# Adding the attention bias on VectorE instead of by TensorE products

**Profile.** How to read it: one execution, slowest core, us unless ns; L and a number is a source line. 1 busy time by engine, 2 the same in 40 slices (tenths; PEclk the granted TensorE clock), 3 DMA queues, 4 the chain that set the end, 5 groups by cost and what they waited for, 6 DMA issues and landing times.

```text
span 3615.8 us, 61501 instructions
## 1 busy us (share of the span) xinstructions
PE 3456.6 (96%) x22082; PEld 3045.9 (84%) x22082; DVE 2279.0 (63%) x3011; ACT 1544.4 (43%) x2161; POOL 828.0 (23%) x772
## 2 busy tenths in 40 slices
PE   7999989949985999999999999999999999999998
PEld 5777766627865999999999999999999999999997
DVE  2299987755654555555555566666666676676675
ACT  2222246653432333334444444444445445454554
POOL 0000032331221222222222222321221222222322
PEclk8999999979987999999999999999999999999999
DMA  3000000022224555555556656666667777667666
GB/s 113 24 18 24 1 25 0 0 53 97 102 90 133 153 163 175 174 171 172 173 176 177 179 174 186 194 213 213 205 216 218 217 225 222 217 219 231 217 214 198
DMA packets 385224, 539.62 MB, mean 149 GB/s; under 512 B 22242, under 2 KB 288483, under 8 KB 385092
## 3 DMA queue, kind: packets, MB, share of 16 engines
q1 hardware_dynamic: 356372, 454.56, 38.2%
q0 software_dynamic: 25712, 82.50, 10.0%
q10 hardware_dynamic: 3040, 1.14, 0.1%
HBM read 478.74 MB, written 59.38 MB: 149 GB/s over the span
## 4 chain that ended last, share of the span: by engine, by line
PE 68%; DMA 0%; DVE 0%; issue 0%; ACTq 0%; ACT 0%; POOLq 0%
PE experts_gu_ps L1885 14%; PE experts_gu_ps L1886 14%; PE experts_gu_ps L1884 14%; PE experts_dn_ps L1900 8%; PE experts_dn_ps L1898 8%; PE experts_dn_ps L1899 8%; PE experts_xt_ps L1863 2%; DMA experts_xs<-hn_rows,experts_index 0%; DMA experts_index<-slot_list 0%; DVE experts_wl L1932 0%; ACTq L1687 0%; DVE experts_xl L1940 0%; ACT experts_xh L1805 0%; POOLq L1600 0%; POOLq L1730 0%
## 5 line engine op out<-in xcount | busy, mean ns | idle before, releaser
L1884 PE MATMUL experts_gu_ps<-experts_xh,experts_wh 128*128 128x256 f32 (+12 forms) x4096 | 1185.2, 289 | 2.9 <-DVE experts_xl L1940 1.6
L1885 PE MATMUL experts_gu_ps<-experts_xl,experts_wh 128*128 128x256 f32 (+12 forms) x4096 | 1185.8, 289 | 0.0
L1886 PE MATMUL experts_gu_ps<-experts_xh,experts_wl 128*128 128x256 f32 (+12 forms) x4096 | 1185.0, 289 | 0.0
L1932 DVE TENSOR_TENSOR experts_wl<-experts_raw,experts_wh 128x2048 fp32r<-128x2048 f32 x388 | 1012.0, 2615 | 196.2 <-ACT experts_wh L1799 196.2
L1884 PEld LDWEIGHTS experts_gu_ps<-experts_xh,experts_wh 128*128 128x128 f32 x4096 | 779.3, 190 | 4.9 <-issue 3.7
L1885 PEld LDWEIGHTS experts_gu_ps<-experts_xl,experts_wh 128*128 128x128 f32 x4096 | 779.7, 190 | 1.2
L1886 PEld LDWEIGHTS experts_gu_ps<-experts_xh,experts_wl 128*128 128x128 f32 x4096 | 779.2, 190 | 0.2 <-issue 0.2
L1799 ACT ACTIVATE experts_wh<-experts_raw 128x2048 fp32r<-128x2048 f32 x388 | 740.3, 1908 | 12.2 <-DMA experts_raw<-in_w_gate_up 11.3
L1966 DVE TENSOR_SCALAR experts_g_act<-experts_gu_ps,bias_gu 128x256 f32<-128x256 f32 (+1 forms) x256 | 137.8, 538 | 630.7 <-PE experts_gu_ps L1886 630.7
L1898 PE MATMUL experts_dn_ps<-experts_wh,experts_ah 128*128 128x512 f32 x1232 | 491.4, 399 | 0.0
L1828 ACT ACTIVATE experts_sg<-experts_g_act 128x256 f32<-128x256 f32 (+1 forms) x256 | 118.3, 462 | 857.1 <-DVE experts_g_act L1966 857.1
(11 more groups left out here) (235 smaller groups left out, 3677.5 us busy)
## 6 DMA issues: line engine op xcount, KB each, us to landing
experts_raw<-in_w_gate_up SPq DMA_DIRECT2D x520, 512.0 KB, 4.6
experts_raw<-in_w_down SPq DMA_DIRECT2D x256, 512.0 KB, 4.7
project_x_rows<-in_x SPq DMA_DIRECT2D x16, 512.0 KB, 3.4
route_x_t<-in_x SPq DMA_DIRECT2D x16, 512.0 KB, 4.0
hn_rows<-route_hn SPq DMA_DIRECT2D x16, 512.0 KB, 2.8
out<-route_h2b SPq DMA_DIRECT2D x16, 512.0 KB, 2.7
project_w_in<-in_w_in SPq DMA_DIRECT2D x8, 896.0 KB, 12.0
conv_norm_w_raw<-in_w_out SPq DMA_DIRECT2D x2, 1024.0 KB, 10.2
```

The costliest lines, as they stand in the source:

```text
L1884: nc.tensor.matmul(o, h[:, kk, at], xh[:, kk, 0:width], start=kk == 0, stop=False)
L1885: nc.tensor.matmul(o, h[:, kk, at], xl[:, kk, 0:width], start=False, stop=False)
L1886: mm = nc.tensor.matmul(o, lo[:, kk, at], xh[:, kk, 0:width], start=False, stop=kk == KD - 1)
L1932: nc.vector.tensor_tensor(wl[c % 3][:, ks, :], raw[(2 * c + part) % 3][:, :, :], wh[c % 3][:, ks, :].bitcast(F32), ALU.subtract) \
```

**Starting point.**

- time, median of 3 runs: 3624.44 us (3619.5 to 3626.33)
- profiled execution: 3617.39 us, span 3615.8 us
- mean granted TensorE clock: 0.975
- busy, whole span: PE 3456.6 us, DVE 2279.0 us, ACT 1544.4 us, POOL 828.0 us
- attention stage, first and last score product: 481.5 us and 723.3 us
- busy in 520 to 680 us, inside the attention stage: PE 160.00 us, DVE 127.18 us, ACT 102.26 us, POOL 47.73 us
- granted clock in 520 to 680 us: 1.00

**Task.**

```python
s_win = jnp.einsum('bnqhgd,bnkhd->bhgnqk', qb, kwin).astype(jnp.float32) * scale
s_meta = jnp.einsum('bnqhgd,bmhd->bhgnqm', qb, km).astype(jnp.float32) * scale
dist = jnp.abs(qpos[:, :, None] - kpos[:, None, :])
valid = (kpos >= 0)[:, None, :] & (kpos < S)[:, None, :] & (dist <= WINDOW)
alibi = slopes[:, :, None, None, None] * dist.astype(jnp.float32)[None, None]
s_win = jnp.where(valid, s_win - alibi, NEG_INF)
p = jax.nn.softmax(jnp.concatenate([s_meta, s_win, sink_col], axis=-1), axis=-1)
...
hc = lax.conv_general_dilated(hc, dw_w, window_strides=(1,), padding=[(CONV_PAD, CONV_PAD)], ...)   # depthwise, 31 taps
```

**Patch.** The bias products, the edge tile and the identity tile in reduced precision go. VectorE adds the bias to both heads' scores of a unit in one operation, from PSUM into a double-buffered SBUF tile; in the first and last block it then fills the edge with a memset. The reduction and the exponentials read the SBUF tile. TensorE's next scores wait for the addition of the unit before instead of its exponentials. The convolution steps are as before.

```diff
--- before.py
+++ after.py
@@ -623,9 +623,8 @@
         dist_i = sb("dist_i", [P, KEYS], I32)
         dist = sb("dist", [P, KEYS])
         far = sb("far", [P, KEYS])
-        bias = sb("bias", [P, N_Q, KEYS], F32R)
-        edge = sb("edge", [P, P], F32R)
-        ident = sb("ident_r", [P, P], F32R)
+        bias = sb("bias", [P, N_Q, KEYS])
+        scores = two("scores", [P, N_KV, KEYS])
         sink = sb("sink", [P, N_Q])
         neg_sink = sb("neg_sink", [P, N_Q])
         probs = sb("probs", [P, GROUP, N_KV, KEYS])
@@ -647,12 +646,12 @@
         empty_made = sem("empty_made")
         empty_stored = sem("empty_stored")
         dist_made = sem("dist_made")
-        bias_made = sem("bias_made")
         sink_loaded = sem("sink_loaded")
         meta_staged = sem("meta_staged")
         q_staged = sem("q_staged")
         v_staged = sem("v_staged")
         scores_ready = sem("scores_ready")
+        scores_taken = sem("scores_taken")
         top_ready = sem("top_ready")
         neg_ready = sem("neg_ready")
         gap_ready = sem("gap_ready")
@@ -768,20 +767,10 @@
                     if i == 0:
                         pe.wait_ge(q_staged, b * 2 + 2)
 
-                    wait(pe, exp_done, u - 1)
-                    at = [s_ps[:, i % 2 * N_KV + g, :] for g in range(N_KV)]
+                    wait(pe, scores_taken, u - 1)
                     for g in range(N_KV):
-                        nc.tensor.matmul(at[g][:, 0:KEYS], q_block[bp][half[g], i, :], k_band[bp][half[g], :],
-                                         start=True, stop=False)
-                    outer = isinstance(b, int) and b in (0, BLOCKS - 1)
-                    for g in range(N_KV):
-                        mm = nc.tensor.matmul(at[g][:, 0:KEYS], ident[:, :], bias[:, g * GROUP + i, :],
-                                              start=False, stop=not outer)
-                    if outer:
-
-                        cut = META if b == 0 else META + 2 * P
-                        for g in range(N_KV):
-                            mm = nc.tensor.matmul(at[g][:, cut:cut + P], ident[:, :], edge[:, :], start=False, stop=True)
+                        mm = nc.tensor.matmul(s_ps[:, i % 2 * N_KV + g, 0:KEYS], q_block[bp][half[g], i, :],
+                                              k_band[bp][half[g], :], start=True, stop=True)
                     mm.then_inc(scores_ready, 1)
 
                 def turn(u, b, i, bp):
@@ -818,7 +807,6 @@
                     mm.then_inc(o_ready, 1)
 
                 pe.wait_ge(meta_staged, 2)
-                pe.wait_ge(bias_made, 1)
                 units(pe, [(0, score), (3, value), (2, turn)])
 
             @block.scalar
@@ -831,7 +819,7 @@
                     wait(act, probs_turned, 2 * u - 6)
                     wait(act, inverse_ready, u - 3)
                     for g in range(N_KV):
-                        ins = nc.scalar.activation(probs[:, i, g, :], s_ps[:, i % 2 * N_KV + g, 0:KEYS], ACT.Exp,
+                        ins = nc.scalar.activation(probs[:, i, g, :], scores[i % 2][:, g, :], ACT.Exp,
                                                    scale=SCALE, bias=neg_top[:, i, g:g + 1], accum_out=total[:, i, g:g + 1])
                     ins.then_inc(exp_done, 1)
                     act.wait_ge(gap_ready, u + 1)
@@ -863,22 +851,28 @@
                 setup.after(nc.vector.tensor_copy(dist[:, :], dist_i[:, :]))
                 setup.after(nc.vector.tensor_scalar(far[:, :], dist[:, :], -1.0, None, ALU.mult))
                 setup.after(nc.vector.tensor_tensor(dist[:, :], dist[:, :], far[:, :], ALU.max))
-                nc.vector.tensor_scalar(edge[:, :], dist[:, 0:P], 0.0, NEG, ALU.mult, ALU.add)
-                nc.vector.tensor_copy(ident[:, :], k.ident[:, :])
                 setup.after(nc.vector.tensor_scalar(far[:, :], dist[:, :], float(P), NEG, ALU.is_gt, ALU.mult))
                 for h in range(N_Q):
                     slope = 2.0 ** (-8.0 * (h + 1) / N_Q)
                     ins = nc.vector.scalar_tensor_tensor(out=bias[:, h, :], in0=dist[:, :], scalar=-slope / SCALE,
                                                          in1=far[:, :], op0=ALU.mult, op1=ALU.add)
-                ins.then_inc(bias_made, 1)
+                setup.after(ins)
                 dve.wait_ge(sink_loaded, 16)
                 setup.after(nc.vector.tensor_scalar(neg_sink[:, :], sink[:, :], -1.0, None, ALU.mult))
 
                 def soft(u, b, i, bp):
 
                     dve.wait_ge(scores_ready, u + 1)
-                    nc.vector.tensor_reduce(top[:, i, :], s_ps[:, i % 2 * N_KV:i % 2 * N_KV + N_KV, 0:KEYS], AX_X,
-                                            ALU.max).then_inc(top_ready, 1)
+                    wait(dve, exp_done, u - 1)
+                    nc.vector.tensor_tensor(scores[i % 2][:, :, :], s_ps[:, i % 2 * N_KV:i % 2 * N_KV + N_KV, 0:KEYS],
+                                            bias[:, :, :].rearrange("p (g i) n -> p i g n", g=N_KV)[:, i, :, :],
+                                            ALU.add).then_inc(scores_taken, 1)
+                    dve.wait_ge(scores_taken, u + 1)
+                    if isinstance(b, int) and b in (0, BLOCKS - 1):
+
+                        cut = META if b == 0 else META + 2 * P
+                        setup.after(nc.vector.memset(scores[i % 2][:, :, cut:cut + P], NEG))
+                    nc.vector.tensor_reduce(top[:, i, :], scores[i % 2][:, :, :], AX_X, ALU.max).then_inc(top_ready, 1)
 
                     wait(dve, gap_ready, u - 3)
                     wait(dve, exp_done, u - 3)
```

**Outcome.** New time over old: 1.0063, so slower.

| | before | changed |
|---|---|---|
| time, median of 4 runs each | 3621.97 us | 3645.05 us (3643.66 to 3645.62) |
| ratio to the kernel before, 95% interval | | 1.0063 (1.0051 to 1.0075) |
| profiled execution, span | 3615.8 us | 3642.5 us |
| PE / DVE busy in 520 to 680 us | 160.00 / 127.18 us | 129.08 / 146.51 us |
| granted clock there | 1.00 | 0.95 |

What follows compares the result with a forecast made beforehand. The bound was to move from TensorE (3.85 us a unit) to VectorE (4.36 us): +31 us over sixty units, -2.5 last four, +1.5 edge fills, -1 setup, +29 us in all, giving 3654 us, range 3636 to 3676 us.

Steps and rivals of the forecast that it cites:

- The claim that TensorE set the pace before and would need 3.22 us after: Attention stage: TensorE busy throughout at 3.85 us a unit; without the bias products, 0.63 us, it would need 3.22 us.
- The addition's price, 0.98 us: VectorE's added operation over 800 elements: between 0.96 us, scaled from a 1024-element addition, and the reduction's 0.99 us from PSUM.
- VectorE's new period, 4.36 us: VectorE per unit: 3.30 us occupied plus 0.98 plus 0.13, less perhaps 0.05, so VectorE becomes the bound.
- The step from the addition to the reduction: VectorE's reduction now waits for the addition: 0.13 us a unit, priced by the negated maximum's start 0.15 us after a reduction.
- The rest of VectorE's round, 3.30 us: VectorE's occupied part of each 3.85 us unit before the change, the other 0.55 us being its wait for TensorE.
- the 0.05 us expected back from a reduction that reads SBUF: VectorE's reduction, reading SBUF after the change, would perhaps save 0.05 us a unit, 4.41 to 4.36 us.
- The count of units that pay: Sixty of the 64 attention units carry two convolution steps and go from 3.85 to 4.36 us: +31 us.
- The clock, told as a risk: TensorE idles a quarter of each unit; at half clock its 3.22 us could exceed 5 us, time about 3710 us.
- The sum: Whole kernel: +31 us for sixty units, -2.5 us last four, +1.5 us edge fills, -1 us setup: +29 us.
- first eight units, with their edge fills: Start of the attention units: the longer VectorE period as in the sixty units, plus some +1.5 us for the first block's fills.
- last four units and the stage's end: Last four of the 64 units: they stay with TensorE and gain about 0.6 us each, -2.5 us.
- setup, to the first unit's start: Setup ahead of the attention units: it loses about 1 us of its time.

**Why the prediction was right, and which terms of its sum were off.**

**Main cause.** The addition puts 0.98 us on VectorE in each unit of attention. VectorE was free for only 0.55 us of a unit's 3.85 us, because it also makes two convolution steps there. So the bound moved from TensorE to VectorE, and a unit of the program's loop (48 of the 64 units; the first and last eight are written out) takes 4.22 us where none of the clock's falls comes in. The 0.63 us of bias products saved on TensorE bought nothing in those units. The kernel with the addition alone, bias products kept, took 3640.8 us where the kernel before took 3619.0 us on the same chip; the whole change cost 23.1 us (3645.05 against 3621.97 us, ratio 1.0051 to 1.0075). With the convolution steps moved behind the units in both kernels the same change was 36.6 us faster (3669.1 against 3705.7 us), though both took longer than the kernel before.

**The claim that TensorE set the pace before and would need 3.22 us after.** It held: with VectorE relieved of the convolution, the changed kernel took 3.28 us a unit, and the kernel before 3.85 us.

**The addition's price, 0.98 us, scaled from a larger addition and from the reduction of the same size.** It held: 980 ns. The table in the Trainium skill, "VectorE: DVE Perf Modes", section "The TRN2 errata — SBUF-src ops pay a fixed extra latency per instruction", gives 120 cycles plus one an element at 0.96 GHz for a PSUM source, an estimate of 958 ns for 800 elements; the trace is 22 ns above it.

**VectorE's new period, 4.36 us.** This term was too large by 0.14 us: the loop's units without a fall of the clock take 4.22 us on average, two neighbours 4.18 and 4.23 us. The step from the addition to the reduction was taken as 0.13 us, near the 0.15 us of the step from the reduction to the negated maximum. It costs 0.03 us: the addition starts at 599.98 us, takes 0.98 us, and the reduction starts at 600.99 us. The rest of VectorE's round, 3.30 us by the profile before, is 3.17 to 3.22 us when it no longer waits for TensorE, in part because neighbouring operations then overlap: this addition starts at 599.98 us, while the store before it is shown until 599.64 + 0.42 = 600.06 us. And the 0.05 us expected back from a reduction that reads SBUF didn't come: 986 ns against 992 ns from PSUM. The same table of the Trainium skill puts an SBUF source 62 cycles below a PSUM source, by estimate 65 ns, and the section says under it that this SBUF row came out too low for a copy; the measured difference here is 6 ns, and the measurement decides.

**The count of units that pay.** Sixty units were charged 0.51 us each. The 48 units of the loop paid 0.37 us each, without the clock's falls. The twelve others with convolution steps don't go by that period: the first eight paid 6.3 us together, and the last four nothing. The clock may have a part in the first eight: it stood at 0.50 until 504.2 us, some 20 us into the units, where the kernel before had 1.00 from 488.0 us, some 3 us into them; how much of the 6.3 us that is wasn't tried. The first unit starts 5.4 us earlier, where 1 us was forecast. Of that, 3.1 us is VectorE's wait for the first unit's products, which no longer run behind the making of the bias, and 2.3 us the edge tile and the identity's copy, which VectorE no longer makes.

**The clock, told as a risk with its own price of some 60 us more and left out of the sum.** It happened, at a tenth of that, and in single units instead of throughout. Seven of the 48 loop units took 4.95 to 5.19 us. In each stretch of this kind the granted clock had fallen to half after TensorE idled for VectorE's store of the output (1.77 to 1.80 us each time). They cost 6.2 us together, over a quarter of the loss. With ten useless transposes put into that wait the clock stayed at 1.00, no unit of the loop took over 4.29 us, and the stage was 4.6 us shorter than the changed kernel's.

**The sum.** By parts of the attention stage, the forecast's terms against what the two profiled executions show:

| | forecast | measured |
|---|---|---|
| 48 units of the loop, without the clock's falls | +24.5 us | +17.9 us |
| falls of the clock in the loop | not in the sum | +6.2 us |
| first eight units, with their edge fills | +5.6 us | +6.3 us |
| the next four units with convolution steps, behind the loop | +2.0 us | -0.2 us |
| last four units and the stage's end | -2.5 us | -2.1 us |
| setup, to the first unit's start | -1 us | -5.4 us |
| sum | +28.6 us | +22.7 us |

The period that was too long and the falls that the sum lacked nearly cancel, which is luck. The 6 us between forecast and measurement come mostly from the setup and from the four units behind the loop.

**What to carry to other kernels.**

Before moving work from the engine that bounds a stage, take the other engine's wait per round from its idle column; the move pays only as far as the work fits there, here 0.55 us of room (0.63 to 0.68 us once the overlap of its operations is counted) for 0.98 us of work. If a second task fills that engine, ask first whether it can go elsewhere, since that decides the sign of the same change (36.6 us faster with room, 23.1 us slower without). It has to go where it costs less than the change gives: behind the units it made both kernels longer (3669.1 us with the change, against 3619.0 us for the kernel before with the steps in the units). When TensorE stops being the bound, look at where its idle time gathers: waits of up to 1.8 us in every second unit brought the clock down seven times, and waits of 0.5 to 0.8 us did not. TensorE was also busier in all with the short waits (147 and 150 of 160 us, against 129), so the runs don't tell the length of a wait from the sum of them.

**What the runs showed of the hardware.**

- The granted clock fell to 0.50 five times in the 160 us from 520 to 680 us, in which TensorE was busy 129.08 us. It idled there for VectorE's store in one piece every second unit, 1.6 us on average (30.9/19). With waits of 0.68 us (13.0/19) and 146.96 us busy in the kernel with the addition alone, and with 0.54 us (10.3/19) and 149.66 us busy in the kernel with useless transposes, the clock stayed at 1.00. The Trainium skill, "TensorE: Matmul & The Clock Gate", section "What's actually happening", says that a gate sets the array's clock by how busy TensorE has been recently; the traces agree: in these 160 us the clock fell in the kernel with 129.08 us busy alone.
- Most of those waits brought no fall: the loop has 17 waits of 1.77 to 1.80 us, and seven of them were followed by one. What picks the seven was not tried and stays open.
- A reduction of 800 float32 elements takes 986 ns from SBUF and 992 ns from PSUM.
- Units of the same work run quicker where the program is written out than in the loop: in the kernel with useless transposes the last four with convolution steps took 4.01 and 3.67 us in turn, those in the loop 4.17 to 4.29 us. In the loop VectorE starts the convolution steps 0.25 to 0.29 us after the start of the reciprocal ahead of them, and in the written-out units 0.08 us; and in every second unit of the loop one of the two steps takes 1.08 to 1.12 us instead of 0.76 us. The cause was not tried.
